# Second feed-forward product of a three-layer block: from eight block products to seven, with weight sums made in place

## The edit

With the halves of the channels (11 chunks each) and of the columns as blocks, the product is made from seven block products of 11 chunks in place of eight. VectorE forms four sums of the activation (`s1` to `s4`) and four of the weights, each written over weights in the ring. The block products are added into the residual rows one by one, ten additions of 128x512 in place of four. Ring slots are released in another order, slots 0 and 1 in the last block product; the first tile of the third layer is loaded ahead of the stream's. TensorE no longer waits at the start for ScalarE and VectorE to finish the stage ahead. GpSimd clears the channel edges that `s1` to `s3` wrote over.

```diff
+    KH = FFC // 2
+    RAW, PAIRS = ((0, 4), (4, 4), (8, 3)), ((0, 3), (3, 2), (5, 3), (8, 3))
+    P1_P6, P2, P3, P5, P7, P4 = 6, 4, 5, 7, 0, 1
...
     @block.tensor
     def _(pe):
-        k.wait_finished(pe, "vector", "scalar", "gpsimd")
-        def product(t, h, c, order):
...
-        for c in order:
-            for h in range(2):
-                last = product(0, h, c, order)
...
+        pe.wait_ge(k.psum_free[f.earlier_slot], f.earlier_free)
+        landed(pe, 0, 4, 8)
+        product(P1_P6, tokens(0, 0), 0, 0)
+        k.wait_finished(pe, "vector", "scalar")
+        landed(pe, 12, 16, 20)
+        product(P2, tokens(0, 1), 1, 0)
+        pe.wait_ge(k.vectors, S4)
+        product(P3, s4, 1, 1)
+        pe.wait_ge(k.vectors, S1)
+        product(P5, s1, 0, 1, ready=summed(RAW, T1))
+        pe.wait_ge(f.added, 1)
+        product(P1_P6, s2, 1, 1, fresh=False, ready=summed(PAIRS, T2))
+        for at, last in multiply(P7, s3, 0, 0, ready=summed(PAIRS, T3)):
+            if at in (3, 7):
+                last.then_inc(k.tile_done[f.tile_of(at)[0]], 1)
+        last.then_inc(f.out_done, 1)
+        for at, last in multiply(P4, tokens(1, 1), 1, 0, ready=summed(PAIRS, T4)):
+            if at == KH + 2:
+                turn_normed(k, pe, f, 0)
...
     @block.vector
+        for at, n in RAW:
+            landed(dve, at, at + n - 1)
+            w = f.weights(k, at, n)
+            combine(w[:, :, cols(1)], w[:, :, cols(1)], w[:, :, cols(0)], ALU.subtract)
+        combine(s1, tokens(1, 0), tokens(1, 1), ALU.add)
+        combine(s2, s1, tokens(0, 0), ALU.subtract, (S1,))
+        combine(s3, tokens(0, 0), tokens(1, 0), ALU.subtract)
+        combine(s4, tokens(0, 1), s2, ALU.subtract, (S2,))
+        dve.wait_ge(f.out_done, 1)
+        add(0, 0, P1_P6)
+        dve.wait_ge(f.out_done, 2)
+        dve.wait_ge(f.added, 1)
+        add(0, 0, P2)
+        dve.wait_ge(f.gain_landed, 16)
+        weigh(0, 0, 2)
+        landed(dve, 12, 16, 20)
+        dve.wait_ge(f.out_done, 3)
+        add(0, 1, P3)
+        for at, n in PAIRS:
+            w, first_half = f.weights(k, KH + at, n), f.weights(k, at, n)
+            combine(w[:, :, cols(1)], w[:, :, cols(1)], first_half[:, :, cols(1)], ALU.subtract, (T1 + len(RAW),))
+        for i, (at, n) in enumerate(PAIRS):
+            w, first_half = f.weights(k, KH + at, n), f.weights(k, at, n)
+            combine(first_half[:, :, cols(0)], w[:, :, cols(1)], first_half[:, :, cols(0)], ALU.subtract, (T2 + i + 1,))
+        for at, n in PAIRS:
+            w = f.weights(k, KH + at, n)
+            combine(w[:, :, cols(0)], w[:, :, cols(0)], w[:, :, cols(1)], ALU.subtract)
+        dve.wait_ge(f.out_done, 4)
+        dve.wait_ge(f.added, 3)
+        add(0, 1, P5)
+        add(1, 1, P5)
+        dve.wait_ge(f.out_done, 5)
+        dve.wait_ge(f.added, 5)
+        add(0, 1, P1_P6)
+        weigh(0, 1, 6)
+        add(1, 1, P1_P6)
+        add(1, 0, P1_P6)
+        norm(0)
+        dve.wait_ge(f.out_done, 6)
+        dve.wait_ge(f.added, 8)
+        add(1, 1, P7)
+        weigh(1, 1, 9)
+        add(1, 0, P7)
+        turned_vector(k, dve, f, 0, gain_of)
+        last_product_done(dve)
+        dve.wait_ge(f.added, 10)
+        add(1, 0, P4)
+        weigh(1, 0, 11)
+        norm(1)
+        turned_vector(k, dve, f, 1, gain_of)
```

More of the change, by code:

```diff
@@ L2355, in __init__, with weights @@
         self.rows = k.xn
[L2357 to L2363, removed]
+        self.earlier_slot = k.next_slot
+        self.earlier_free = k.copied[k.next_slot] + 1
     def tile_of(self, c):
         return next(tile for tile in self.tiles if tile[2] <= c < tile[2] + tile[3])
+    def weights(self, k, first, n):
+        at = (2 * SLOT + first * D) if first < 16 else (first - 16) * D
+        return k.ring[:, at:at + n * D].rearrange("p (c n) -> p c n", n=D)
 def ffn_out(k, f, act_t, first, ahead):
@@ L2381, in ffn_out, with tokens, landed, last_product_done @@
     q = st.half
+    KH = FFC // 2
+    RAW, PAIRS = ((0, 4), (4, 4), (8, 3)), ((0, 3), (3, 2), (5, 3), (8, 3))
+    P1_P6, P2, P3, P5, P7, P4 = 6, 4, 5, 7, 0, 1
+    v0 = k.count["vectors"]
+    T1, S1, S2, S3, S4 = v0, v0 + 4, v0 + 5, v0 + 6, v0 + 7
+    T2 = v0 + 7
+    T3 = T2 + len(PAIRS)
+    T4 = T3 + len(PAIRS)
+    rows = act_t.rearrange("p (c s) -> p c s", s=S)
+    chan = k.chan[:, :, :].rearrange("p c s -> p (c s)")
+    s1, s2, s3 = [chan[:, n * KH * P:(n + 1) * KH * P].rearrange("p (c s) -> p c s", s=P) for n in range(3)]
+    s4 = k.xn[:, :, :].rearrange("p t n -> p (t n)")[:, 0:KH * P].rearrange("p (c s) -> p c s", s=P)
     def cols(h):
         return slice(h * BANK, (h + 1) * BANK)
+    def tokens(t, kh):
+        return rows[:, kh * KH:(kh + 1) * KH, t * P:(t + 1) * P]
+    def landed(engine, *chunks):
+        for c in chunks:
+            slot, before, _, _ = f.tile_of(c)
+            engine.wait_ge(k.w_landed[slot], 16 * (before + 1))
+    def last_product_done(engine):
+        slot, before, _, _ = f.tile_of(FFC - 1)
+        engine.wait_ge(k.tile_done[slot], before + 2)
     block = k.next_stage()
@@ L2389, in _ @@
         sp.dma_start(gain, k.ins["final_norm_g_2"].partition_broadcast(P)).then_inc(f.gain_landed, 16)
+        issue(k, sp, [first["load"]])
         issue(k, sp, ahead)
-        issue(k, sp, [first["load"]])
+    @block.gpsimd
+    def _(pool):
+        pool.wait_ge(f.out_done, 6)
+        nc.gpsimd.memset(k.chan[:, 6:16, 0:PAD], 0.0)
+        nc.gpsimd.memset(k.chan[:, 6:16, PAD + S:CHW], 0.0)
+        k.finish(pool, "gpsimd")
     @block.tensor
     def _(pe):
-        k.wait_finished(pe, "vector", "scalar", "gpsimd")
@@ L2396, in product @@
-        def product(t, h, c, order):
[L2397 to L2402, removed]
-        for c in order:
-            for h in range(2):
-                last = product(0, h, c, order)
-                if c == order[-1]:
-                    last.then_inc(f.out_done, 1)
@@ L2408, in _, with multiply @@
[L2408 to L2413, removed]
-                last.then_inc(k.tile_done[slot], 1)
[L2415 to L2423, removed]
+        def multiply(bank, rows_of, kh, h, fresh=True, ready=None):
+            for c in range(KH):
+                if ready:
+                    ready(c)
+                at = kh * KH + c
+                last = nc.tensor.matmul(k.ps[:, bank, :], rows_of[:, c, :], f.weights(k, at, 1)[:, 0, cols(h)],
+                                        start=fresh and c == 0, stop=c == KH - 1, skip_group_check=True)
+                yield at, last
@@ new lines, in product, with summed, ready @@
+        def product(*args, **kwargs):
+            for at, last in multiply(*args, **kwargs):
+                pass
+            last.then_inc(f.out_done, 1)
+        def summed(pieces, base):
+            def ready(c):
+                for n, (at, _) in enumerate(pieces):
+                    if c == at:
+                        pe.wait_ge(k.vectors, base + n + 1)
+            return ready
+        pe.wait_ge(k.psum_free[f.earlier_slot], f.earlier_free)
+        landed(pe, 0, 4, 8)
+        product(P1_P6, tokens(0, 0), 0, 0)
@@ L2425, in project_rows @@
+        last.then_inc(f.out_done, 1)
+        for at, last in multiply(P4, tokens(1, 1), 1, 0, ready=summed(PAIRS, T4)):
+            if at == KH + 2:
+                turn_normed(k, pe, f, 0)
+            slot, before, at_c, n = f.tile_of(at)
+            if at == at_c + n - 1:
+                last.then_inc(k.tile_done[slot], 1)
         def project_rows(bank, t, chunks):
@@ L2432, in _ @@
         pe.wait_ge(f.hT_dve, 1)
+        pe.wait_ge(f.added, 10)
         project_rows(0, 0, range(DC)).then_inc(first_done, 1)
@@ L2441, in _, with combine, add, weigh @@
     def _(dve):
[L2442 to L2448, removed]
+        def combine(out, a, b, op, waits=()):
+            for count in waits:
+                dve.wait_ge(k.vectors, count)
+            nc.vector.tensor_tensor(out, a, b, op).then_inc(k.vectors, 1)
+        def add(t, h, bank):
+            part = k.x[:, t, cols(h)]
+            nc.vector.tensor_tensor(part, part, k.ps[:, bank, :], ALU.add).then_inc(f.added, 1)
+        def weigh(t, h, count):
+            dve.wait_ge(f.added, count)
+            nc.vector.tensor_tensor(k.xs[:, t, cols(h)], k.x[:, t, cols(h)], gain[:, cols(h)], ALU.mult).then_inc(f.scaled, 1)
+        def norm(t):
             r, r_next = st.rstd[:, t:t + 1], st.rstd[:, TT + t:TT + t + 1]
@@ L2459, in _ @@
             nc.vector.tensor_scalar(k.x[:, t, :], k.xs[:, t, :], r, None, ALU.mult)
-            turned_vector(k, dve, f, t, gain_of)
+        for at, n in RAW:
[48 more added lines that the diff above has]
+        turned_vector(k, dve, f, 1, gain_of)
         k.finish(dve, "vector")
@@ L2466, in _ @@
         for t in range(TT):
[L2467 to L2470, removed]
+            for i, (h, count) in enumerate((((0, 2), (1, 6)), ((1, 9), (0, 11)))[t]):
+                act.wait_ge(f.added, count)
```

(9 more changed lines are left out.)

## What the kernel has to compute

```python
def second_block(x, ...):
    ...
    hf = rmsnorm(x, norm_ffn_g[l])
    gate, up = jnp.split(hf @ w_ffn_in[l], 2, axis=-1)
    x = x + (jax.nn.silu(gate) * up) @ w_ffn_out[l]     # 256 x 2816 times 2816 x 1024
    return rmsnorm(x, final_norm_g)
...
def third_block(x, mem, ...):
    h = rms_norm_3(x, norm_mix_g[l])
    ... = split_columns(h @ w_in[l])
    ...
    x = x + expert_choice_ffn(rms_norm_3(x, norm_ffn_g[l]), ...)   # 16 experts
```

## Baseline

| | us |
|---|---|
| median of 3 runs | 2056.36 (2054.15 to 2057.93) |
| the profiled execution, by its own time | 2054.53 |
| its span in the profile | 2052.7 |
| TensorE busy (PE) | 1739.3 (85%) |
| VectorE busy (DVE) | 481.8 (23%) |
| ScalarE busy (ACT) | 298.6 (15%) |
| mean granted TensorE clock | 0.917 |

### One profiled run, no edit

One profiled execution on the slowest core, in us unless ns is written; L12 is line 12 of the kernel. 1 busy time (PEld: TensorE's weight loads), 2 busy tenths in 40 slices (PEclk: granted clock), 3 DMA queues, 4 the chain that ended last, 5 costly groups with the idle time before them and its releaser, 6 DMA issues.

```text
span 2052.7 us, 27005 instructions
## 1 busy us (share of the span) xinstructions
PE 1739.3 (85%) x12036; PEld 1096.2 (53%) x12036; DVE 481.8 (23%) x863; ACT 298.6 (15%) x525; POOL 6.0 (0%) x8
## 2 busy tenths in 40 slices
PE   7999999999999999999999976776666666666667
PEld 4857876888699548899786522222222222222222
DVE  1324422433455122355443200000000000000001
ACT  2230303341211021230230100000000000000001
POOL 1000000000000000000000000000000000000000
PEclk9999999999999999999999997778878878888888
DMA  9631370443295124401528999999999999999997
GB/s 326 225 123 44 122 287 4 163 164 138 86 320 176 72 92 135 154 2 53 164 72 358 386 418 430 435 432 430 431 435 431 430 433 433 431 430 434 432 431 323
DMA packets 109715, 558.57 MB, mean 272 GB/s; under 512 B 14328, under 2 KB 49214, under 8 KB 95806
## 3 DMA queue, kind: packets, MB, share of 16 engines
q1 hardware_dynamic: 109001, 556.09, 67.4%
q10 hardware_dynamic: 628, 1.20, 0.2%
HBM read 556.22 MB, written 1.05 MB: 271 GB/s over the span
## 4 chain that ended last, share of the span: by engine, by line
PE 63%; DMA 34%; DVE 2%; ACT 1%; issue 0%; SPq 0%; ACTq 0%; DVEq 0%
DMA ring<-in_w_exp_up 17%; DMA ring<-in_w_exp_down 17%; PE ps L388 11%; PE ps L841 8%; PE ps L2188 7%; PE ps L3767 5%; PE ps L547 4%; PE ps L2400 4%; PE ps L3726 4%; PE ps L588 4%; PE ps L396 2%; PE ps L2878 2%; PE ps L686 1%; DMA ring<-in_w_ada 1%; PE ps L869 1%; PE ps L2835 1%
## 5 line engine op out<-in xcount | busy, mean ns | idle before, releaser
L3767 PE MATMUL ps<-ring,xn 128*32 128x512 f32 x2016 | 314.4, 779 | 166.5 <-DMA ring<-in_w_exp_up 114.9
L3767 PEld LDWEIGHTS ps<-ring,xn 128*32 128x32 f32 x2016 | 72.7, 137 | 364.9 <-issue 186.2
L3726 PE MATMUL ps<-ring,hT 128*32 128x512 f32 x976 | 151.4, 773 | 105.3 <-DMA ring<-in_w_exp_down 104.8
L388 PE MATMUL ps<-hT,ring 128*128 128x256 f32 x1040 | 230.7, 381 | 1.8 <-ACTq L206 1.5
L388 PEld LDWEIGHTS ps<-hT,ring 128*128 128x128 f32 x1040 | 195.7, 190 | 31.0 <-issue 4.6
L841 PE MATMUL ps<-hT,ring 128*128 128x256 f32 x768 | 179.8, 383 | 0.6 <-issue 0.5
L841 PEld LDWEIGHTS ps<-hT,ring 128*128 128x128 f32 x768 | 140.9, 190 | 21.5 <-issue 3.6
L3726 PEld LDWEIGHTS ps<-ring,hT 128*32 128x32 f32 x976 | 34.8, 135 | 209.8 <-DMA ring<-in_w_exp_down 123.3
L3884 DVE TENSOR_TENSOR hT<-hT,ps 128x512 f32<-128x512 f32 x16 | 11.0, 688 | 567.6 <-PE ps L3767 567.6
L3597 PEld LDWEIGHTS ps<-xn,xs 128*128 128x128 f32 x512 | 62.3, 192 | 56.9 <-issue 56.2
L547 PE MATMUL ps<-chan,ring 128*128 128x256 f32 x352 | 76.6, 380 | 1.6 <-DVEq L206 0.8
(11 more groups left out here) (584 smaller groups left out, 1710.4 us busy)
## 6 DMA issues: line engine op xcount, KB each, us to landing
ring<-in_w_exp_gate SPq DMA_DIRECT2D x28, 4096.0 KB, 23.5
ring<-in_w_exp_up SPq DMA_DIRECT2D x28, 4096.0 KB, 25.3
ring<-in_w_exp_down SPq DMA_DIRECT2D x27, 4096.0 KB, 23.5
ring<-in_w_in SPq DMA_DIRECT2D x27, 2048.0 KB, 7.8
ring<-in_w_ffn_in SPq DMA_DIRECT2D x11, 2048.0 KB, 8.9
ring<-in_w_exp_gate SPq DMA_DIRECT2D x7, 2048.0 KB, 14.2
ring<-in_w_exp_up SPq DMA_DIRECT2D x7, 2048.0 KB, 11.2
ring<-in_w_exp_down SPq DMA_DIRECT2D x6, 2048.0 KB, 20.0
```

Of the source, the lines that this page charges most:

```text
L388: last = nc.tensor.matmul(k.ps[:, 2 * slot + n // 2, (n % 2) * S:(n % 2 + 1) * S], wt[:, c, n * P:(n + 1) * P], src[:, c, 0:S], start=c == ...
L3726: last = nc.tensor.matmul(k.ps[32 * i:32 * i + 32, Y + h, :], act_t[:, i, j, :], down_row(2 * GATES + j, i, opening)[:, h * BANK:(h + 1) * ...
L3767: last = nc.tensor.matmul(hidden_block(j, bank), xe[:, 2 * n + cc, :], hidden_columns(slot(q, EFF, opening)[:, cc, :], j), start=n == 0 an ...
```

## Forecast, written ahead of the run

The prediction took TensorE to bound the kernel where the change acts: 9.5 us of products left out plus 1.0 us of early start make 10.5 us, and 2056.4 - 10.5 = 2045.9 us. It predicted 2046 us, range 2041 to 2051.

## Timing with the edit

New time over old: 0.9947, so faster.

| | us |
|---|---|
| before, median of 5 | 2055.27 (2051.62 to 2057.93) |
| changed, median of 5 | 2045.42 (2043.69 to 2052.63) |
| ratio | 0.9947, 95% interval 0.9932 to 0.9963 |
| changed, a second set, median of 6 (last experiment) | 2043.95 (2042.53 to 2048.73), ratio 0.9942 (0.9929 to 0.9956) |

The change makes the kernel faster by 0.5%, 9.9 us by the first medians; 2046 with a range of 2041 to 2051 had been predicted. The profiled execution of the changed kernel is the longest of the first five, 2052.63 us, against 2054.53 us of the profiled one before. So the two have to be read stage by stage.

The account below looks back on a forecast made before the run.

Parts of the forecast that it names:

- TensorE bounds the stage: In the block products, TensorE's chain of waits runs through 88 products without a gap, 72.37 and 3.45 us.
- The size, 9.5 us for 11 products: In the block products, 11 of 88 equal products are dropped at 0.864 us each, 9.5 us less TensorE work.
- The early start: At the stage's entrance, starting without the wait for VectorE gives back the 1.0 us after the stage ahead's last product.
- VectorE keeps ahead: Beside the block products, VectorE's sums and additions end before they are wanted; first tile normed at 56 us, wanted at 60.
- The next weights: At the stage's end, loads released in the last block product have the tail of 14 us to land.
- The way to the other side: Strided in-place sums at twice the cost: first tile normed at 76, its turn holds TensorE, about 2062 us; slower 0.03.
- the gain reaches the end: Behind the stage, everything starts when it ends, so the gain of 10.5 us should reach the kernel's end.
- the experts only start earlier: In the experts behind the stage, weight reading too starts when the stage ends; no change of their own length was counted.

Follow-up runs that it names:

- last experiment: The changed kernel with no edit, run again on one chip with the kernel that has both parts taken back: 2043.95 us (6 runs), ratio 0.9942 (0.9929 to 0.9956).

## Review

### Why the prediction was right, and where it was off

The prediction was 2046 us, from 9.5 us of products and 1.0 us of an earlier start; 2045.4 and, in a second set, 2044.0 us were measured, against 2055 to 2056 before. The main cause of the gain is the block product left out: TensorE does 77 products of 128x512 in place of 88, the distance from one to the next stays at 0.86 us, and the block products take 66.34 us where 75.82 stood. With the eighth block product put back alone the stage has its old length (90.85 us to the projection, 90.92 before, 81.43 with the change) and the kernel took 2053.0 us; with the entrance wait put back as well it took 2056.5 us, a ratio of 1.0002 (0.9994 to 1.0011) to the kernel before.

- That TensorE bounds the stage, so that products left out come off the end: right. In both kernels it stands idle for about 1 us or less from the stage ahead to its last product.
- The size, 9.5 us for 11 products: right, 9.48 by the chains of waits.
- The early start, taken as the whole pause of 1.0 us: mis-sized. The pause shrank from 1.04 to 0.37 us; with the wait back in the changed kernel it was 1.02. So the trace gives 0.65 us. The times give more: by medians 3.6 us between the changed kernel with and without the wait (2049.0 and 2045.4), 3.5 us between the two kernels with eight block products (2056.5 and 2053.0). The intervals of the ratios overlap in both pairs, so that it may be scatter. In the pair with eight block products, 2.7 us of it stand in the experts, from their first products to the end: 901.8 us with the wait and 899.1 without. In the other pair the experts take 899.1 and 899.2 to 899.4, and the profile with the wait has a lower granted clock in two stretches behind the block products. Whether the start is worth more than its 0.65 us stays open.
- That VectorE keeps ahead: right, with its margins. Sums up to the fourth row sum were expected at 14 us after the first block product and ended at 13.2; the first tile normed at 56 against a turn at 60, and it was 54.6 against 59.5. With 17.8 us of the sums left out the block products took the same 59.46 and 6.88 us and the kernel 2044.8 us. The next weights, taken to land in the tail, did so: no transfer held TensorE ahead of the projection.
- The way to the other side, sums at twice the cost, the turn of the first tile (its transposition on TensorE) holding TensorE, 2062 us: it did not come about, and the mechanism is real. With the twelve last weight sums formed twice, TensorE waited 13.3 us at that turn, and the kernel took 2062.6 us, slower than before. The margin is 4.9 us; 19.9 us more of VectorE work cost 16.9 us in the stage, the 15.0 beyond the margin and 1.8 more because the granted clock fell to 1.2 GHz in the wait. That last term was not thought of, so that the closeness of 2062 and 2062.6 is in part luck.
- That the gain reaches the end because everything behind starts earlier: right in the times, and not in every execution. In the first profiled execution with the change the lead of 6.2 us at 949 us was gone at 984; the granted clock was 0.57 in the 20 us from 960, against 1.00 before, in the same code. In a second profile of the same kernel it was 1.00 there and the lead of over 7 us reached the experts. These two executions took 2052.6 and 2044.2 us; that the rest of the changed kernel's scatter, from 2042.5 us up, is of the same kind is likely and not shown.
- That the experts only start earlier, a term put at nothing: their own length changed too. From their first products to the end they take 902.1 us before, 901.8 with both the eighth block product and the wait put back, and 899.0 to 899.4 in the six other profiles. One read of expert weights (`w_exp_down`, started between 1187 and 1206 us) lasted 19.2 and 19.6 us in the first two, and 16.7 to 16.9 in the six. It is the likely source of these 2.7 us, but no run isolates it, and why it is slower where both parts are absent is open. With it the profiles add up to 9.48 + 0.65 + 2.7 = 12.8 us, where the two sets of medians give 9.9 and 12.2. So the predicted 10.5 us is right for its main term, 9.5 us; that the total fits this well owes something to luck.

### What to carry to other kernels

Where one engine runs without a pause and another is a quarter busy, a seven-product scheme brings what the trace gives for the products left out, if the sums have their place between products: write down when each sum is ready and when it is wanted, and find the one event with the least margin. Here it was no weight sum but the turn of a normed tile behind eight additions, with 4.9 us to spare, and work beyond that margin cost TensorE its whole length here, and 1.8 us of lower clock on top. Judge a half per cent by repeated times and by the stage's own length, with the granted clock of the stage beside it, as one profiled execution can hide the whole gain in a slower clock far behind the change.

### What the runs showed of the hardware that was not expected

- In a stretch of small products (64x64 and 32x32, float32) the granted clock fell to 0.50 with PE recorded as busy all the time: 4.00 of 4.00 us busy in each window from 964 to 976 us, with no idle time of TensorE in them:

```profile
964.00:968.00 4.00, 4.00 (x60) 4.00 (x59) 1.11 (x2) 0.00 (x0) 0.00 (x0) 0.50 1.24 254
968.00:972.00 4.00, 4.00 (x61) 4.00 (x59) 0.28 (x1) 0.85 (x2) 0.00 (x0) 0.50 0.66 134
972.00:976.00 4.00, 4.00 (x53) 4.00 (x53) 1.38 (x3) 0.00 (x0) 0.00 (x0) 0.50 0.62 123
```

  Just before, at 956 to 960, TensorE was busy for 2.67 of 4 us at 1.00; the second profile has the same 2.67 us there, and 1.00 behind it. All eight profiles of this study have some dip between 940 and 980 us. Two of them, the changed kernel's first and the one with only the entrance wait put back, have this long one: from the first 32x32 product to the experts they take 208.8 and 208.3 us, the other six 201.5 to 203.8, so that it costs some 5 to 7 us. What decides it was not isolated.
- VectorE's in-place sums over strided weights and TensorE's reads of the same ring did not slow each other: the block products ahead of the turn took 59.46 us with the twelve sums whole and with them cut to one column of 512 each.
